# Reordering the per-engine programs of the mixing stage in a 2-layer hybrid decoder kernel

## The chip, the cores and the metric

The kernel runs on one core of a Trainium2 chip. The metric is the device time of one execution in microseconds (us). Each of the engines takes its instructions strictly in the order in which the program gives them: PE (TensorE) multiplies, DVE (VectorE) and ACT (ScalarE) work element by element, POOL (GpSimd) does some element work, SP (SyncE) issues the weight transfers. Engines are tied together by semaphores alone: an instruction waits until a semaphore has reached a value, and everything behind it on its engine waits too.

## The reference

Two decoder layers are computed for 320 tokens: one prompt of 256 and eight continuing sequences of 8. Per layer:

```
x = x + 0.5 * SwiGLU_1(RMSNorm(x))
h = RMSNorm(x);  P = h @ w_in            # 26 column tiles of 128
o = concat[RWKV7(P_rw), RGLRU(P_rg), GatedDeltaNet(P_gdn), GLA(P_gla)]
x = x + o @ w_out
x = x + 0.5 * SwiGLU_2(RMSNorm(x))
```

After the last layer comes a final RMSNorm. The four mixers are recurrences: RWKV7 and the gated delta net need, per 64-token chunk and head, a triangular inverse, decayed key and query products and a running state; GLA needs scores decayed per channel; RG-LRU is a short convolution, two gates and a linear scan. The output is y for all tokens and the new states. All of it is float32.

## The kernel before

**Tiling.** Tokens lie along the free axis (320 columns), features on the 128 partitions. A float32 product is made of three products of split operands (`three`, lines 453 to 457): high by high, high by low, low by high. A weight unit (128 x 1024) is loaded by SP, ACT writes its high part (`split_hi`, line 1053), DVE subtracts to get the low part (`split_lo`, line 1408), and PE then uses it in 24 matmuls of 320 columns (`tile_mm`, line 462). The FFNs are loops over such units.

**The mixing stage.** Between the two FFNs of a layer stand the 26 input tiles. PE's list (lines 973 to 1043) puts small matmuls of the mixers between the tiles: `rw_products` (line 611, 64x128 products of RWKV), `rw_rows` (line 630, transposes), ten steps `inverse_t` and `inverse_y` (lines 730 and 740) for each of two triangular inverses by doubling, and so on. Tile 9 is cut in two halves by `half_tile`, with `rw_products` in its middle. `recurrences` (line 763) then walks the four chunks.

**The order of the work** is written out by hand, one list per engine. DVE's is at lines 1907 to 2034: `evac(m)` reads tile m's result out of PSUM, `ahead(m)` is `split_lo` of the unit that tile m + 4 uses, `inverse(g, l)` (line 1777) merges a level of an inverse and transposes it for PE's next `inverse_t`, `gdn_conv(j)` is a four-tap convolution. `rw_masks` (line 1542) reads the results of `rw_products` and must be done before `rw_rows`. ACT's list is at lines 1155 to 1294: `ahead(m)` there is `split_hi`, which waits until PE has finished with the slot (`slot_free`), and `inverse_t` (line 1138) copies a product that PE's `inverse_y` needs. So PE waits for `XY0`, given by DVE's `inverse(0, l)`, ahead of `inverse_t`, and for `T0`, given by ACT, ahead of `inverse_y`. POOL does `masked` (line 2131) as soon as DVE has evacuated tile 25.

Of the kernel before, what the change touches and what calls it, by code (L numbers as in the profile page):

```python
# [16 lines left out]
ACT = mybir.ActivationFunctionType  # L17
# [156 lines left out]
def program(nc, xT, wts, par, cst, sin, mst, yT, sout, mout):  # L174
    with ExitStack() as ctx:  # L175
# [181 lines left out]
        S = {}  # L357
# [90 lines left out]
        def _(pe):  # L448
# [141 lines left out]
            def rw_sums(layer):  # L590
                on(pe, layer, "sg")
                on(pe, layer, "kk_sq")
                for p in range(2):
                    ins = pe.matmul(ps[:, 4 + p, 0:TOK], C("hones"), rsq[:, p, :], start=True, stop=True)
                put(ins, "kk_sum")
# [363 lines left out]
            def out_part(layer, n):  # L959
# [5 lines left out]
                for m in range(3):  # L965
# [4 lines left out]
                    if n == 3:  # L970
                        ins.then_inc(unit_used.sem, 1)

            between = {4: lambda l: lora(l), 5: lambda l: (rw_sums(l), gla_gate(l)), 10: lambda l: rw_rows(l), 11: lambda l: (inverse_t(l, 0, 1), gdn_decay(l), rk_sums(l)),
                       12: lambda l: inverse_y(l, 0, 1), 13: lambda l: (inverse_t(l, 0, 2), gdn_base(l)),
                       14: lambda l: inverse_y(l, 0, 2), 15: lambda l: (inverse_t(l, 0, 3), gdn_sums(l)),
                       16: lambda l: inverse_y(l, 0, 3), 17: lambda l: (inverse_t(l, 0, 4), gdn_beta(l)),
# [1 line left out]
            for layer in range(DEPTH):  # L978
                ffn(layer, 0)
                norm_tiles(layer, IN0, 1)  # L980
                for m in range(RING, T_Z):
                    if m == 9:
                        half_tile(layer, m, 0)
                        rw_products(layer)
                        half_tile(layer, m, 1)
                        continue
                    on(pe, layer, in_read, m - 1 if m >= RING + 2 else m - 3)
                    tile_mm(layer, IN0 + m, m % 2)
                    if m in between:
                        between[m](layer)  # L990
# [61 lines left out]
        def _(act):  # L1052
# [55 lines left out]
            for layer in range(DEPTH):  # L1108
# [25 lines left out]
                def ahead(*ms):  # L1134
                    for m in ms:
                        split_hi(layer, IN0 + RING + m)
# [85 lines left out]
                ahead(13)  # L1222
                inverse_t(0, 2)
                ahead(14)
                ahead(15)
                act.wait_ge(S["conv"].sem, S["conv"].upto(layer))
                conv_silu(4, 6, "cq")
                act.preload_act_table_set("natural_log_exp_and_others")
                act.wait_ge(S["Gdiff"].sem, S["Gdiff"].upto(layer))
                say(act.activation(E[:], E[:], ACT.Exp), "E")  # L1230
# [56 lines left out]
                on(act, layer, "lBl")  # L1287
                st(act.activation(lkd, lkd, ACT.Exp, scale=1.0 / GLA_TAU))
                say(act.activation(lB, lB, ACT.Exp, scale=1.0 / GLA_TAU), "leB")
                inverse_t(1, 5)  # L1290
                ahead(25)
                on(act, layer, "gla_rows_mm")
# [19 lines left out]
                    say(act.activation(ysq[g][:], src, ACT.Square), f"ysq{g}")  # L1312

                r_evac("rR", RR[0], 0)
                act.wait_ge(S["rg_y"].sem, S["rg_y"].upto(layer))
                on(act, layer, "rgc_kept")
                st(act.activation(rgt[:], rr[:], ACT.Tanh, scale=4.0))
                say(act.activation(rga[:], rr[:], ACT.Exp, scale=-4.0), "rg_a")
                act.preload_act_table_set("silu_and_others")
                r_evac("rU", UU[0], 0)  # L1320
                st(act.activation(gz[:], gz[:], ACT.Silu))
# [83 lines left out]
        def _(ve):  # L1405
# [50 lines left out]
            for layer in range(DEPTH):  # L1456
# [132 lines left out]
                def gdn_decays():  # L1589
# [2 lines left out]
                    on(ve, layer, "Gb")  # L1592
                    on(ve, layer, "Gc")
                    st(tt(E[:], chunked(Gb), Gc.unsqueeze(3).broadcast_to([128, NC, 2, CH]), ALU.subtract))

                def gdn_bounds():
                    st(ts(bar, tri[:, :, 1, :], 1e30, -1e30, ALU.mult, ALU.add))
                    st.settle()
                    e_ = E[:].rearrange("q c p t -> q (c p) t")
                    st(tt(e_[:, 0:8, :], e_[:, 0:8, :], bar[:, 0, :].unsqueeze(1).broadcast_to([128, 8, CH]), ALU.min))  # L1600
                    say(tt(e_[:, 8:10, :], e_[:, 8:10, :], bar[:, 1, :].unsqueeze(1).broadcast_to([128, 2, CH]), ALU.min), "Gdiff")
                    on(ve, layer, "bPi")
                    gl = list(last_minus(Gd, Gb, True))
                    st(gl[0]); say(gl[1], "Glast")
# [186 lines left out]
                def recurrences():  # L1791
# [32 lines left out]
                                say(ve.tensor_copy(dst, src), "gM")  # L1824

                    g_r(0)
                    ahead(25)
                    g_u(0)
                    rg_root(0)
                    g_m(0)  # L1830
                    gla_chain()
                    rg_root(1)

                    g_r(1)
                    rg_root(2)
# [91 lines left out]
                evac(6)  # L1927
                rw_keys()
                rw_scaled()
                evac(7)  # L1930
                gla_floor()
                rw_rest()
                ahead(6)
                ahead(7)
                rw_reads()
                gdn_gate()
# [14 lines left out]
                gdn_conv(2)  # L1951
                evac(12)
                ahead(12)
                inverse(0, 1)
                rw_gain()
                gdn_conv(3)
                evac(13)
                ahead(13)
                gdn_conv(4)
                evac(14)  # L1960
                gdn_decays()
                inverse(0, 2)
                ahead(14)
                gdn_conv(5)
                gdn_bounds()
                evac(15)
                ahead(15)
                evac(16)
                inverse(0, 3)
                ahead(16)  # L1970
                evac(17)
                ahead(17)
                gdn_keys()
# [37 lines left out]
                ahead(24)  # L2011
                take(3)
                inverse(1, 4)
                take(4)
                gla_reads(5)
                gla_reads(6)
                gla_ends()
                evac(25)
                take(5)
                take(6)  # L2020
                inverse(1, 5)
                rg_steps()
                recurrences()
                on(ve, layer, "ysq1")
                gated(1)
# [280 lines left out]
```

## Time and profile before

| what | value |
|---|---|
| median of 3 runs | 1448.79 us |
| lowest, highest | 1445.36, 1450.51 us |
| the profiled execution's own time | 1445.36 us |
| its span, first to last instruction | 1443.6 us |
| PE busy (matmul) | 1382.2 us, 96% |
| DVE busy | 841.5 us, 58% |
| ACT busy | 746.3 us, 52% |
| POOL busy | 85.0 us, 6% |
| mean granted TensorE clock | 0.993 |

The span is the time between the first and the last instruction; 1.8 us of the execution's time lie around it. A row of the timeline gives the start, the duration, engine, line and tiles, a count of merged instructions and, in brackets, how long the engine was idle before it and what ended that. Rows with one line can be from a helper: L1412 is every `split_lo`, L1787 and L1774 are the merge and the transpose of `inverse`, L1560 and L1557 the taps of `gdn_conv`, L606 `rw_products`, L626 `rw_rows`, L737 and L745 `inverse_t` and `inverse_y`.

### The profile page before, as it was taken

Reading aid. Unit: us, or ns where it says so; the run is one execution under the profiler, and the core shown is the slowest. Engines: PE = TensorE matmul, PEld = TensorE weight load, DVE = VectorE, ACT = ScalarE, POOL = GpSimd, SP = SyncE. Lnnn points to the kernel's source line nnn. Section 1 sums busy time; section 2 is a strip of 40 time slices with the busy share of each in tenths; the row PEclk is TensorE's granted clock in tenths of the full one; section 3 lists DMA queues with packets and bytes.
Section 4 is the critical chain, followed back from the end, with each engine's and each line's share of the span. In section 5 each row is a group of like instructions: output and inputs, shape, how many; then the busy total and the mean of one; then the engine's idle time right before and its main releaser. Section 6 shows DMA issues by size and latency. Waiting matters only on the chain. (4 is left out here: it accounts for less than half of the span.)

```text
span 1443.6 us, 31520 instructions
## 1 busy us (share of the span) xinstructions
PE 1382.2 (96%) x12552; PEld 1335.4 (93%) x12552; DVE 841.5 (58%) x1302; ACT 746.3 (52%) x981; POOL 85.0 (6%) x114
## 2 busy tenths in 40 slices
PE   5999999999999999999999999999999899999997
PEld 5999999888987999999999999998888788999996
DVE  3655533897775565553375554358886657555432
ACT  6656522835345565652276564246444447655422
POOL 1000000100040100000010000010001401000000
PEclk9999999999999999999999999999999999999999
DMA  6444444312211554444454444432222034444440
GB/s 245 159 151 154 147 158 146 117 60 88 76 47 47 173 163 155 150 148 155 145 162 146 152 153 155 150 112 93 89 89 67 31 136 139 151 154 150 155 145 37
DMA packets 50766, 185.86 MB, mean 129 GB/s; under 512 B 5760, under 2 KB 6272, under 8 KB 50176
## 3 DMA queue, kind: packets, MB, share of 16 engines
q1 hardware_dynamic: 49104, 177.37, 37.9%
q10 hardware_dynamic: 1584, 7.35, 1.5%
q8 instruction: 61, 1.00, 0.3%
q14 instruction: 17, 0.14, 0.0%
HBM read 180.14 MB, written 4.56 MB: 128 GB/s over the span
## 5 line engine op out<-in xcount | busy, mean ns | idle before, releaser
L455 PE MATMUL ps<-xh,wh 128*128 128x320 f32 x1952 | 615.9, 316 | 28.3 <-DVE xl L1425 20.8
L456 PE MATMUL ps<-xl,wh 128*128 128x320 f32 x1952 | 606.3, 311 | 0.0
L457 PE MATMUL ps<-xh,wl 128*128 128x320 f32 x1952 | 606.3, 311 | 0.0
L1412 DVE TENSOR_TENSOR wl<-raw,wh 128x1024 fp32r<-128x1024 f32 x332 | 407.6, 1229 | 248.4 <-ACT wh L1058 248.0
L1058 ACT ACTIVATE wh<-raw 128x1024 fp32r<-128x1024 f32 x332 | 349.3, 1055 | 317.8 <-PE ps L457 313.7
L455 PEld LDWEIGHTS ps<-xh,wh 128*128 128x128 f32 x1952 | 369.3, 189 | 39.9 <-DVE wl L1412 18.5
L456 PEld LDWEIGHTS ps<-xl,wh 128*128 128x128 f32 x1952 | 369.7, 189 | 1.0
L457 PEld LDWEIGHTS ps<-xh,wl 128*128 128x128 f32 x1952 | 369.6, 189 | 0.0
L455 PE MATMUL ps<-hid_h,wh 128*128 (+1 forms) x704 | 217.9, 310 | 4.3 <-DVE hid_l L1447 4.3
L457 PE MATMUL ps<-hid_h,wl 128*128 (+1 forms) x704 | 217.5, 309 | 0.0
L456 PE MATMUL ps<-hid_l,wh 128*128 (+1 forms) x704 | 217.5, 309 | 0.0
L1438 DVE TENSOR_TENSOR gus<-ps,rstd 128x320 f32<-128x320 f32 x88 | 43.2, 491 | 257.4 <-PE ps L457 232.4
L455 PEld LDWEIGHTS ps<-hid_h,wh 128*128 128x128 f32 x704 | 132.1, 188 | 5.3 <-issue 5.3
L456 PEld LDWEIGHTS ps<-hid_l,wh 128*128 128x128 f32 x704 | 132.2, 188 | 0.0
L457 PEld LDWEIGHTS ps<-hid_h,wl 128*128 128x128 f32 x704 | 132.1, 188 | 0.0
L1097 ACT ACTIVATE gus<-gus 128x320 f32<-128x320 f32 x88 | 41.6, 473 | 151.9 <-DVE gus L1438 151.8
L2068 POOL TENSOR_TENSOR ar<-ar 128x320 f32<-128x320 f32 x42 | 37.4, 890 | 798.7 <-ACT ar L1078 774.1
L1101 ACT ACTIVATE hid_h<-gus 128x320 f32 x88 | 41.4, 471 | 48.8 <-DVE gus L1443 48.6
L1058 ACT ACT_TABLE_LOAD x45 | 57.7, 1283 | 2.5 <-PEq L2301 1.7
L1097 ACT ACT_TABLE_LOAD x44 | 56.5, 1283 | 0.8
L1443 DVE TENSOR_TENSOR gus<-gus 128x320 f32<-128x320 f32 x88 | 42.7, 485 | 3.9 <-ACT gus L1097 3.9
L1447 DVE TENSOR_TENSOR hid_l<-gus,hid_h 128x320 f32 x88 | 42.7, 485 | 0.0
(282 smaller groups left out, 1045.9 us busy)
## 6 DMA issues: line engine op xcount, KB each, us to landing
raw<-wts SPq DMA_DIRECT2D x332, 512.0 KB, 3.5
ms<-mst ACTq DMA_DIRECT2D x2, 1440.0 KB, 6.6
mout<-ms ACTq DMA_DIRECT2D x2, 1440.0 KB, 6.5
x<-xT SPq DMA_DIRECT2D x4, 320.0 KB, 6.4
yT<-x SPq DMA_DIRECT2D x4, 320.0 KB, 2.2
cs<-cst SPq DMA_DIRECT2D x1, 650.0 KB, 9.4
pr<-par ACTq DMA_DIRECT2D x1, 429.0 KB, 3.3
pr<-par ACTq DMA_DIRECT2D x1, 425.0 KB, 5.6
```

The costliest lines, as they stand in the source:

```text
L455: pe.matmul(out, a, rh, start=start, stop=False)
L456: pe.matmul(out, a, rl, start=False, stop=False)
L457: return pe.matmul(out, b, rh, start=False, stop=stop)
L1058: act.activation(wh[:, s, :], raw_of(layer, n), ACT.Copy).then_inc(hi_ready.sem, 1)
L1097: act.activation(gus[:, m, :], gus[:, m, :], ACT.Silu).then_inc(sil_ready.sem, 1)
L1101: act.activation(hid_h[:, at, :].rearrange("q a t -> q (a t)"), gus[:, m, :], ACT.Copy).then_inc(hh_ready.sem, 1)
L1412: tt(wl[:, s, :], raw_of(layer, n), wh[:, s, :].bitcast(F32), ALU.subtract).then_inc(lo_ready.sem, 1)
L1438: tt(gus[:, m, :], ps[:, 2 * m, 0:TOK], rstd[:], ALU.mult).then_inc(gs_ready.sem, 1)
L1443: tt(gus[:, m, :], gus[:, m, :], gus[:, 2 + m, :], ALU.mult).then_inc(act_ready.sem, 1)
L1447: tt(hid_l[:, at, :].rearrange("q a t -> q (a t)"), gus[:, m, :], hid_h[:, at, :].rearrange("q a t -> q (a t)").bitcast(F32), ALU.subtract ...
L2068: ins = gp.tensor_tensor(nsq[:, 0, :], nsq[:, 0, :], nsq[:, k, :], ALU.add)
```

## The change

Nothing is added or removed; calls are moved. On PE, tile 9 is one piece again and `rw_products` stands ahead of it, behind tile 8. On DVE, seven places of the list are written in another order, `gdn_bounds` becomes the end of `gdn_decays`, `rg_steps` comes earlier, and the last `ahead(25)` leaves `recurrences`. On ACT, `ahead(15)` goes behind a SiLU and two RG-LRU activations come earlier.

```diff
--- before.py
+++ after.py
@@ -970,7 +970,8 @@
                     if n == 3:
                         ins.then_inc(unit_used.sem, 1)
 
-            between = {4: lambda l: lora(l), 5: lambda l: (rw_sums(l), gla_gate(l)), 10: lambda l: rw_rows(l), 11: lambda l: (inverse_t(l, 0, 1), gdn_decay(l), rk_sums(l)),
+            between = {4: lambda l: lora(l), 5: lambda l: (rw_sums(l), gla_gate(l)), 8: lambda l: rw_products(l),
+                       10: lambda l: rw_rows(l), 11: lambda l: (inverse_t(l, 0, 1), gdn_decay(l), rk_sums(l)),
                        12: lambda l: inverse_y(l, 0, 1), 13: lambda l: (inverse_t(l, 0, 2), gdn_base(l)),
                        14: lambda l: inverse_y(l, 0, 2), 15: lambda l: (inverse_t(l, 0, 3), gdn_sums(l)),
                        16: lambda l: inverse_y(l, 0, 3), 17: lambda l: (inverse_t(l, 0, 4), gdn_beta(l)),
@@ -979,11 +980,6 @@
                 ffn(layer, 0)
                 norm_tiles(layer, IN0, 1)
                 for m in range(RING, T_Z):
-                    if m == 9:
-                        half_tile(layer, m, 0)
-                        rw_products(layer)
-                        half_tile(layer, m, 1)
-                        continue
                     on(pe, layer, in_read, m - 1 if m >= RING + 2 else m - 3)
                     tile_mm(layer, IN0 + m, m % 2)
                     if m in between:
@@ -1222,9 +1218,9 @@
                 ahead(13)
                 inverse_t(0, 2)
                 ahead(14)
-                ahead(15)
                 act.wait_ge(S["conv"].sem, S["conv"].upto(layer))
                 conv_silu(4, 6, "cq")
+                ahead(15)
                 act.preload_act_table_set("natural_log_exp_and_others")
                 act.wait_ge(S["Gdiff"].sem, S["Gdiff"].upto(layer))
                 say(act.activation(E[:], E[:], ACT.Exp), "E")
@@ -1287,6 +1283,10 @@
                 on(act, layer, "lBl")
                 st(act.activation(lkd, lkd, ACT.Exp, scale=1.0 / GLA_TAU))
                 say(act.activation(lB, lB, ACT.Exp, scale=1.0 / GLA_TAU), "leB")
+                act.wait_ge(S["rg_y"].sem, S["rg_y"].upto(layer))
+                on(act, layer, "rgc_kept")
+                st(act.activation(rgt[:], rr[:], ACT.Tanh, scale=4.0))
+                say(act.activation(rga[:], rr[:], ACT.Exp, scale=-4.0), "rg_a")
                 inverse_t(1, 5)
                 ahead(25)
                 on(act, layer, "gla_rows_mm")
@@ -1312,10 +1312,6 @@
                     say(act.activation(ysq[g][:], src, ACT.Square), f"ysq{g}")
 
                 r_evac("rR", RR[0], 0)
-                act.wait_ge(S["rg_y"].sem, S["rg_y"].upto(layer))
-                on(act, layer, "rgc_kept")
-                st(act.activation(rgt[:], rr[:], ACT.Tanh, scale=4.0))
-                say(act.activation(rga[:], rr[:], ACT.Exp, scale=-4.0), "rg_a")
                 act.preload_act_table_set("silu_and_others")
                 r_evac("rU", UU[0], 0)
                 st(act.activation(gz[:], gz[:], ACT.Silu))
@@ -1592,8 +1588,6 @@
                     on(ve, layer, "Gb")
                     on(ve, layer, "Gc")
                     st(tt(E[:], chunked(Gb), Gc.unsqueeze(3).broadcast_to([128, NC, 2, CH]), ALU.subtract))
-
-                def gdn_bounds():
                     st(ts(bar, tri[:, :, 1, :], 1e30, -1e30, ALU.mult, ALU.add))
                     st.settle()
                     e_ = E[:].rearrange("q c p t -> q (c p) t")
@@ -1824,12 +1818,11 @@
                                 say(ve.tensor_copy(dst, src), "gM")
 
                     g_r(0)
-                    ahead(25)
+                    rg_root(0)
                     g_u(0)
-                    rg_root(0)
+                    rg_root(1)
                     g_m(0)
                     gla_chain()
-                    rg_root(1)
 
                     g_r(1)
                     rg_root(2)
@@ -1927,10 +1920,10 @@
                 evac(6)
                 rw_keys()
                 rw_scaled()
-                evac(7)
+                ahead(6)
                 gla_floor()
                 rw_rest()
-                ahead(6)
+                evac(7)
                 ahead(7)
                 rw_reads()
                 gdn_gate()
@@ -1951,23 +1944,22 @@
                 gdn_conv(2)
                 evac(12)
                 ahead(12)
-                inverse(0, 1)
                 rw_gain()
                 gdn_conv(3)
+                inverse(0, 1)
                 evac(13)
                 ahead(13)
                 gdn_conv(4)
+                gdn_conv(5)
                 evac(14)
+                ahead(14)
                 gdn_decays()
                 inverse(0, 2)
-                ahead(14)
-                gdn_conv(5)
-                gdn_bounds()
                 evac(15)
                 ahead(15)
                 evac(16)
+                ahead(16)
                 inverse(0, 3)
-                ahead(16)
                 evac(17)
                 ahead(17)
                 gdn_keys()
@@ -2011,15 +2003,16 @@
                 ahead(24)
                 take(3)
                 inverse(1, 4)
+                rg_steps()
                 take(4)
                 gla_reads(5)
+                gla_ends()
                 gla_reads(6)
-                gla_ends()
+                take(5)
                 evac(25)
-                take(5)
                 take(6)
+                ahead(25)
                 inverse(1, 5)
-                rg_steps()
                 recurrences()
                 on(ve, layer, "ysq1")
                 gated(1)
```

The first place is DVE between tiles 12 and 13 of the first layer, where the inverse `inverse(0, 1)` (COPY_PREDICATED and STREAM_TRANSPOSE, which write into `raw`, the place of the matrices Y and X) stands. Before, from `ahead(12)` (`wl<-raw,wh`) on:

```order
L1412 TENSOR_TENSOR wl<-raw,wh 128x1024
L1787 COPY_PREDICATED raw<-cs,ps 128x640
L1774 STREAM_TRANSPOSE raw<-raw 128x640
L1540 TENSOR_TENSOR ar<-ps,ar 128x640
L1560 TENSOR_SCALAR ar<-ar,pr 128x344
L1557 SCALAR_TENSOR_TENSOR ar<-ar,pr 128x344 x3
L1471 TENSOR_TENSOR ar<-ps,rstd 128x256
```

and now:

```order
L1408 TENSOR_TENSOR wl<-raw,wh 128x1024
L1536 TENSOR_TENSOR ar<-ps,ar 128x640
L1556 TENSOR_SCALAR ar<-ar,pr 128x344
L1553 SCALAR_TENSOR_TENSOR ar<-ar,pr 128x344 x3
L1781 COPY_PREDICATED raw<-cs,ps 128x640
L1768 STREAM_TRANSPOSE raw<-raw 128x640
L1467 TENSOR_TENSOR ar<-ps,rstd 128x256
```

The product with the RWKV sums and `gdn_conv(3)` (one TENSOR_SCALAR and three further taps) stood behind the merge and its transpose and now stand ahead of them.

The second place is DVE around `inverse(0, 2)`. Before, from the evacuation of tile 14 (written with the factor of GLA's queries) on:

```order
L1479 SCALAR_TENSOR_TENSOR ar<-ps,rstd 128x320
L1591 COPY tiny<-ps 128x10
L1594 TENSOR_TENSOR ar<-ar,tiny 128x640
L1787 COPY_PREDICATED raw<-cs,ps 128x640
L1774 STREAM_TRANSPOSE raw<-raw 128x640
L1412 TENSOR_TENSOR wl<-raw,wh 128x1024
L1560 TENSOR_SCALAR ar<-ar,pr 128x344
L1557 SCALAR_TENSOR_TENSOR ar<-ar,pr 128x344 x3
L1597 TENSOR_SCALAR ar<-cs 128x128
L1600 TENSOR_TENSOR ar<-ar 128x512
L1601 TENSOR_TENSOR ar<-ar 128x128
L1586 TENSOR_TENSOR ar<-ar 128x2x256
```

and now, from `gdn_conv(5)`'s taps on:

```order
L1556 TENSOR_SCALAR ar<-ar,pr 128x344
L1553 SCALAR_TENSOR_TENSOR ar<-ar,pr 128x344 x3
L1475 SCALAR_TENSOR_TENSOR ar<-ps,rstd 128x320
L1408 TENSOR_TENSOR wl<-raw,wh 128x1024
L1587 COPY tiny<-ps 128x10
L1590 TENSOR_TENSOR ar<-ar,tiny 128x640
L1591 TENSOR_SCALAR ar<-cs 128x128
L1594 TENSOR_TENSOR ar<-ar 128x512
L1595 TENSOR_TENSOR ar<-ar 128x128
L1582 TENSOR_TENSOR ar<-ar 128x2x256
L1583 TENSOR_TENSOR ar<-ar 128x2x64
L1781 COPY_PREDICATED raw<-cs,ps 128x640
```

`gdn_conv(5)`, `ahead(14)` (`wl<-raw,wh`) and the five instructions that were `gdn_bounds` and the decay of the last token have moved ahead of the merge.

The third place is DVE at the end of the input tiles. Before, from the last takes on:

```order
L1660 COPY_PREDICATED ar<-cs,ps 128x256 x4
L1787 COPY_PREDICATED ar<-cs,ps 128x512
L1721 TENSOR_SCALAR tiny<-pr 128x2
L1724 TENSOR_TENSOR tiny<-tiny 128x2
L1727 SCALAR_TENSOR_TENSOR ar<-ar 128x640
L1729 TENSOR_SCALAR ar<-ar,tiny 128x320 x2
L1806 TENSOR_TENSOR ar<-ar,ps 128x128
L1412 TENSOR_TENSOR wl<-raw,wh 128x1024
```

and now:

```order
L1654 COPY_PREDICATED ar<-cs,ps 128x256 x2
L1477 TENSOR_TENSOR ar<-ps,rstd 128x320
L1654 COPY_PREDICATED ar<-cs,ps 128x256 x2
L1408 TENSOR_TENSOR wl<-raw,wh 128x1024
L1781 COPY_PREDICATED ar<-cs,ps 128x512
L1800 TENSOR_TENSOR ar<-ar,ps 128x128
```

The four instructions of `rg_steps` are gone from here (they stand some ten rows earlier), and `ahead(25)` has moved ahead of `inverse(1, 5)`'s merge, the COPY_PREDICATED of 512 columns.

## Rows read from the trace of the kernel before

**Rows 1.** The page, busy time: us, share of the span, instructions.
```profile
PE 1382.2 (96%) x12552; PEld 1335.4 (93%) x12552; DVE 841.5 (58%) x1302; ACT 746.3 (52%) x981; POOL 85.0 (6%) x114
```
**Rows 2.** PE's waits: line, released by: us in total, times, longest.
```profile
PE ps L455 <- DVE xl L1425: 20.8, 8, 10.5
```
**Rows 3.** Timeline of PE, first layer: start, duration, line, tiles, [idle before <- releaser].
```profile
293.82 0.39 PE L455 MATMUL ps<-xh,wh 128*128 128x320 f32 x1 [0.58 <-DVE ar L1472]
...
296.15 4.58 PE L606 MATMUL ps<-ar 64*64 64x128 f32 x80 [0.33 <-issue]
300.67 0.41 PE L455 MATMUL ps<-xh,wh 128*128 128x320 f32 x1
...
308.25 3.71 PE L626 MATMUL ps<-cs,ar 64*64 64x64 f32 x120 [2.03 <-DVE ar L1547]
...
328.01 1.38 PE L737 MATMUL ps<-raw,ar 64*64 64x64 f32 x40
...
334.59 1.38 PE L745 MATMUL ps<-raw 64*64 64x64 f32 x40 [0.37 <-ACT raw L1140]
...
340.49 1.15 PE L737 MATMUL ps<-raw,ar 64*64 64x64 f32 x32 [0.80 <-DVE raw L1774]
...
352.57 1.15 PE L737 MATMUL ps<-raw,ar 64*64 64x64 f32 x32
```
**Rows 4.** Timeline of DVE around `rw_rest`.
```profile
293.13 0.42 DVE L1471 TENSOR_TENSOR ar<-ps,rstd 128x256 f32<-128x256 f32 x1
...
293.59 0.54 DVE L1642 TENSOR_SCALAR ar<-ps,pr 128x320 f32<-128x320 f32 x1
...
294.87 0.84 DVE L1536 TENSOR_TENSOR ar<-ar 128x640 f32<-128x640 f32 x1
295.63 2.35 DVE L1412 TENSOR_TENSOR wl<-raw,wh 128x1024 fp32r<-128x1024 f32 x2
```
**Rows 5.** Timeline of DVE around `inverse(0, 1)`.
```profile
325.38 0.88 DVE L1787 COPY_PREDICATED raw<-cs,ps 128x640 f32<-128x640 uint32 x1
...
327.06 0.79 DVE L1540 TENSOR_TENSOR ar<-ps,ar 128x640 f32<-128x640 f32 x1
...
330.11 0.42 DVE L1471 TENSOR_TENSOR ar<-ps,rstd 128x256 f32<-128x256 f32 x1
```
**Rows 6.** Timeline of DVE around `inverse(0, 2)`.
```profile
333.89 1.22 DVE L1412 TENSOR_TENSOR wl<-raw,wh 128x1024 fp32r<-128x1024 f32 x1 [3.23 <-ACT wh L1058]
...
338.59 0.87 DVE L1787 COPY_PREDICATED raw<-cs,ps 128x640 f32<-128x640 uint32 x1
...
340.26 1.18 DVE L1412 TENSOR_TENSOR wl<-raw,wh 128x1024 fp32r<-128x1024 f32 x1
341.37 0.39 DVE L1560 TENSOR_SCALAR ar<-ar,pr 128x344 f32<-128x344 f32 x1
...
343.51 0.22 DVE L1597 TENSOR_SCALAR ar<-cs 128x128 f32<-128x128 f32 x1
...
345.38 0.48 DVE L1481 TENSOR_TENSOR ar<-ps,rstd 128x320 f32<-128x320 f32 x1
```
**Rows 7.** Timeline of DVE behind `inverse(0, 3)`: `ahead(16)`.
```profile
353.63 1.23 DVE L1412 TENSOR_TENSOR wl<-raw,wh 128x1024 fp32r<-128x1024 f32 x1 [3.18 <-ACT wh L1058]
```
**Rows 8.** Timeline of DVE at the last takes and `rg_steps`.
```profile
412.29 0.84 DVE L1660 COPY_PREDICATED ar<-cs,ps 128x256 f32<-128x256 uint32 x2 [1.22 <-PE ps L697]
...
420.22 0.76 DVE L1721 TENSOR_SCALAR tiny<-pr 128x2 f32<-128x2 f32 x1
...
422.62 0.28 DVE L1806 TENSOR_TENSOR ar<-ar,ps 128x128 f32<-128x128 f32 x1
```
**Rows 9.** Timeline of POOL: `masked`.
```profile
416.91 4.04 POOL L2133 TENSOR_TENSOR xs<-ar,cs 128x512 f32<-128x512 f32 x4 [1.67 <-DVE ar L1481]
```
**Rows 10.** Stretches of 3.3 us: length, busy time (instructions) of PE, PEld, DVE, ACT, POOL, granted clock, DMA.
```profile
485.50:488.80 3.30, 3.30 (x14) 3.30 (x13) 3.30 (x7) 2.88 (x8) 2.61 (x3) 0.50 0.58 192
489.00:492.30 3.30, 3.30 (x25) 3.30 (x24) 3.30 (x6) 2.85 (x6) 2.59 (x3) 1.00 0.00 0
```

## The prediction

> **What bounds the kernel now.** First the page's busy time: PE works 1382.2 us of 1443.6 [rows 1]. Its work stays the same, so only its waits can change, with the clock it runs at. Second, PE's waits: most fall at the norms (20.8 us in 8 waits), outside the change [rows 2]. Third, PE's timeline in the mixing stage, to see which waits the moved calls end, and how much slack there is where PE does not wait; the longest is 2.03 us at `rw_rows` [rows 3]. Fourth, DVE's timeline around the same places [rows 4 to 8]: DVE runs there almost without a pause, or waits for ACT, which waits for PE to free a weight slot. What is put ahead of an `inverse` on DVE therefore pushes it back by its own length, and PE's next `inverse_t` with it once the slack is gone. I work out the first layer; the second repeats it. Durations are from one execution that took 1445.36 us, 1.8 us more than its span.
>
> **rw_products ahead of tile 9.** It needs the last product of `rw_rest`, which ends at 294.87 + 0.84 = 295.71, and starts 0.44 later at 296.15 [rows 3, 4]. On DVE, `ahead(6)` now stands in front (2.35 / 2 = 1.18) and `evac(7)` no longer (293.59 - 293.13 = 0.46) [rows 4], so the product ends at 296.43 and `rw_products` starts at 296.87. Tile 8 was done at 293.82 - 0.58 = 293.24 [rows 3]: PE idles 3.6 us, where it idled 0.58 and 0.33. The products take 300.67 - 296.15 = 4.52. Then come two whole tiles, 48 matmuls, where 36 stood: those 36 ran from 300.67 to 308.25 - 2.03 = 306.22, 0.147 apart with the last one's drain [rows 3]. So PE reaches `rw_rows` at 296.87 + 4.52 + 7.06 + 0.2 for the joints = 308.6. DVE's masks release it at the same time as before, since the instructions in front of them are the same ones in another order. The wait of 2.03 disappears, but it has been paid ahead of the products: net +0.35.
>
> **inverse(0, 1) behind the bonus product and gdn_conv(3).** These take 330.11 - 327.06 = 3.05 [rows 5]. The transpose ended at 327.13 (the next DVE instruction starts some 0.07 before the end of the last), and PE started at 328.01 [rows 3] without waiting. PE follows a transpose by 0.15 (340.26 + 0.08, then 340.49) [rows 3, 6]. Now: 327.13 + 3.05 + 0.35 + 0.15 = 330.68, PE 2.67 late, of which 2.3 is a new wait. What is queued behind it is tile 14 and all after it. The earlier SiLU on ACT gives something back: the copy that PE waited 0.37 for at 334.59 [rows 3] is ready. Total +2.30.
>
> **inverse(0, 2) behind gdn_conv(5), ahead(14) and the bounds.** Conv 343.51 - 341.37 = 2.14, split 341.37 - 340.26 = 1.11, bounds with the last decay 345.38 - 343.51 = 1.87: together 5.12 [rows 6]. Against it stands that `ahead(13)` at 333.89 had waited 3.23 for ACT, and ACT for the SiLU of `gdn_conv(3)`. That convolution is now earlier by the merge and transpose it has overtaken, 327.06 - 325.38 = 1.68 [rows 5], less 0.35. So the merge moves by 5.12 - 1.33 = 3.8. PE was already waiting here (0.80 at 340.49 [rows 3]), so the total is +3.8, with a wait of some 2.3.
>
> **inverse(0, 3) behind ahead(16).** `ahead(16)` starts at 353.63 because ACT gives it late [rows 7]; merge and transpose follow it now: 353.63 + 1.11 + 1.68 + 0.08 + 0.15 = 356.65, against 352.57 [rows 3]: total +4.0 (the merge is of 512 columns here and 640 in rows 5, so this is an upper value; 3.8 is the lower).
>
> **The end of the tiles.** `rg_steps`, 422.62 - 420.22 = 2.40, now stands ahead of `take(4)`, where DVE had waited 1.22 for PE [rows 8]: between 0 and 1.2 late for the next GLA level, 0.4 taken, as `gla_reads(6)` steps back behind `gla_ends`. `ahead(25)` stands ahead of `inverse(1, 5)`, which PE needs to enter the recurrences: +1.1. Beside it runs POOL's masking, four instructions in 4.04 us from just after tile 25's evacuation [rows 9]. A DVE instruction on two columns beside them took 0.76 us and ended at 420.98, when POOL ended at 416.91 + 4.04 = 420.95 [rows 8, 9]. So `ahead(25)` may have to sit out one masking instruction, 0 to 1.0 more. The Trainium skill (SBUF — State Buffer, section "SBUF: two separate sides") states that this pair of ports is an exclusive lock, taken by a VectorE instruction with two SBUF inputs or by a GpSimd one for the whole instruction, the other one blocking fully. By that rule the term is near its upper end, +2.1 for the split; without it, 1.1. The rows agree at the one place quoted. I take 1.2 for the whole end, since PE is late by its own semaphore chain there too, bounds -0.7 (the old waits shrink by the 1.2 that `rg_steps` frees) and +3.3. In the recurrences DVE has one split less, which I bound at 0 and 0.6 and take as -0.1; the `tanh` and `exp` moved on ACT lie in its idle time and cost nothing.
>
> **The sum.** 4.0 + 1.2 - 0.1 = 5.1 per layer, 10.2 for two.
>
> **The clock.** The trace holds four stretches in which the granted clock is 0.50, 1.2 GHz instead of 2.4, each just after PE had waited: one of them follows a norm's wait [rows 10]. In 3.3 us PE then does 14 matmuls instead of 25, which loses 11 x 0.147 = 1.6 us. Waits of about 2 us are followed by one at some places and not at others (not at `rw_rows`). The change makes three waits of 2.3 to 3.6 us per layer and removes one of 2.0. If half of the six are followed by such a stretch that is 4.8 us; part of it sinks in the next wait for DVE, which is there anyway. I take 3, bounds 0 and 9.6.
>
> Together 13.2: 1445.36 + 13.2 = 1458.6 against the profiled execution, 1448.79 + 13.2 = 1462.0 against the median of the three runs shown. The profiled execution is the fastest of them, and the 5 us between the runs may themselves be such clock stretches, so I go between: 1460.
>
> **The rivals.**
> - *The clock stays high.* For it: at the 2.03 us wait in rows 3 it stayed. Against: the new waits are longer. Then +10.2, 1455.6 to 1459.0. Chance 0.26.
> - *POOL's lock and late levels at the end of the stage cost their upper bound* on top of the clock: 2 x 2.1 + 13.2 = +17.4, 1463 to 1466. For it: rows 8 and 9. Against: the split may start between two maskings. Chance 0.05.
> - *One wait only takes another's place.* DVE and PE wait for each other through ACT's splits, so a late PE could lift later waits. For it: the trade at `rw_rows`, net 0.35. Against: at 328.01 and 352.57 PE did not wait at all, so nothing is there to be traded. Within 4 us of before. Chance 0.11.
> - *Faster.* One mechanism: `rw_products` fills the hole in front of `rw_rows`, and tile 9 loses its waits of 0.58 and 0.33: 2.94 per layer, 5.9 us, 1439.5 to 1442.9. It decides when the last product of `rw_rest` is ready at tile 8's end, 293.24; rows 4 put it at 296.43, 3.2 us too late. Chance 0.06.
> - The forecast itself, order and clock together, has 0.52, its own range 1454 to 1466.
>
> **The numbers.** About 0.3% (4.3 us) is what a measurement of this kernel can tell from no change. Slower by more: 0.52 + 0.26 + 0.05 and 0.03 of the trading case = 0.86. Within: 0.08. Faster: 0.06. The range 1450 to 1467 takes in the clock rival and the lock, and leaves out the faster case and most of the trading one.
>
> **What would show it.** In the profile after, PE's timeline should show some 3.5 us idle before the products' line and none at `rw_rows`; 2.3 us before the second `inverse_t` and as much before the third, both released by DVE's transpose; no wait of `inverse_y` for ACT after the second; `ahead(25)` over 1.3 us long, and more than four stretches at clock 0.50. The prediction is wrong if PE's waits for DVE's transposes stay near 0.8 us, or if the products start within a microsecond of tile 8's end.

## The result and the profile after

The changed kernel took 1471.46 us (median of 4 runs, 1470.96 to 1472.88), the kernel before, on the same chip, 1449.3 us (1445.36 to 1450.51). The ratio is 1.016, interval 1.0138 to 1.018: slower by some 22 us. Slower was forecast, but by 11 to 13 us and at most 1467.

The profiled execution of after took 1470.14 us. Its page:

```profile
span 1468.4 us, 31518 instructions
PE 1396.1 (95%) x12552; PEld 1349.6 (92%) x12552; DVE 840.2 (57%) x1302; ACT 747.6 (51%) x981; POOL 87.7 (6%) x114
```

Against [rows 1] DVE, ACT and POOL are busy as long as before, within 3 us. PE has the same 12552 matmuls and is yet busy 13.9 us longer. So they do not only wait more, some of them also run slower. PE's waits, in total, times and longest (us), answer to [rows 2]:

```profile
PE ps L455 <- DVE xl L1421: 21.6, 10, 10.5
PE ps L737 <- DVE raw L1768: 10.3, 6, 2.7
PE ps L606 <- DVE ar L1532: 7.0, 2, 3.5
PE ps L798 <- DVE ar L1781: 6.3, 2, 3.2
```

The first was there before. The second (`inverse_t`) was 1.6 us, the fourth (entry into the recurrences) 3.1 us; the third (`rw_products`) is new, and the wait of `rw_rows`, 4.1 us in two, is gone. With the loss of that wait, the four lines' waits grew by 8.7 + 7.0 + 3.2 - 4.1 = 14.8 us. Of the 20.8 us in [rows 2], which the prediction puts at the norms, one wait of 10.5 us is PE's first, at the start of the program; it too is outside the change. PE's timeline of the first layer (start, duration, what, idle time before), beside [rows 3]:

```profile
297.50 7.29 PE L606 MATMUL ps<-ar 64*64 64x128 f32 x80 [3.49 <-DVE ar L1532]
...
311.96 3.71 PE L626 MATMUL ps<-cs,ar 64*64 64x64 f32 x120
...
334.45 2.40 PE L737 MATMUL ps<-raw,ar 64*64 64x64 f32 x40 [2.66 <-DVE raw L1768]
336.61 2.27 PE L663 MATMUL ps<-cs,ar 64*64 64x1 f32 x40
...
344.88 1.38 PE L745 MATMUL ps<-raw 64*64 64x64 f32 x40
...
352.06 1.15 PE L737 MATMUL ps<-raw,ar 64*64 64x64 f32 x32 [2.08 <-DVE raw L1768]
...
364.48 1.15 PE L737 MATMUL ps<-raw,ar 64*64 64x64 f32 x32 [0.61 <-DVE raw L1768]
```

The waits stand where they were forecast and have about the forecast length (3.49, 2.66 and 2.08 against 3.6, 2.3 and 2.3). What was not forecast is the duration of the first row: the 80 products end 7.3 us after they start, where they took 4.6. The windows say why (columns as in [rows 10], granted clock third from the right):

```profile
296.40:303.00 6.60, 5.50 (x52) 5.53 (x54) 6.43 (x13) 0.00 (x0) 2.01 (x4) 0.50 0.50 156
334.00:344.00 10.00, 9.54 (x99) 9.56 (x100) 6.15 (x12) 2.97 (x4) 0.47 (x2) 0.50 0.15 54
436.30:439.60 3.30, 3.30 (x68) 3.30 (x65) 0.80 (x2) 1.64 (x3) 0.00 (x0) 0.50 0.03 9
1016.60:1023.20 6.60, 5.25 (x50) 5.29 (x52) 6.43 (x14) 0.00 (x0) 2.01 (x4) 0.50 0.00 0
1054.20:1064.20 10.00, 9.81 (x100) 9.82 (x101) 5.89 (x12) 2.74 (x3) 0.47 (x2) 0.50 0.17 54
```

At the new wait of 3.5 us the clock falls to 0.50 (1.2 GHz) for about 6.8 us, the last 1.2 us of the wait included, and at that of 2.66 us for about 10.2 us. In the second window the matmuls of tile 14 start 0.267 us apart instead of 0.147. Ahead of the end of the program, the trace of before has four stretches of 3.4 us at 0.50, 13.7 us in all; that of after has seven, of 3.4 to 10.2 us, 47.8 us in all.

DVE in front of and behind tile 14:

```profile
329.09 0.82 DVE L1536 TENSOR_TENSOR ar<-ps,ar 128x640 f32<-128x640 f32 x1
330.41 0.40 DVE L1556 TENSOR_SCALAR ar<-ar,pr 128x344 f32<-128x344 f32 x1 [0.50 <-DVE ar L1536]
...
340.25 1.80 DVE L1553 SCALAR_TENSOR_TENSOR ar<-ar,pr 128x344 f32<-128x344 f32 x3
344.99 0.49 DVE L1475 SCALAR_TENSOR_TENSOR ar<-ps,rstd 128x320 f32<-128x320 f32 x1 [2.94 <-PE ps L457]
346.14 1.23 DVE L1408 TENSOR_TENSOR wl<-raw,wh 128x1024 fp32r<-128x1024 f32 x1 [0.66 <-ACT wh L1054]
...
350.16 0.87 DVE L1781 COPY_PREDICATED raw<-cs,ps 128x640 f32<-128x640 uint32 x1
351.06 0.84 DVE L1768 STREAM_TRANSPOSE raw<-raw 128x640 f32<-128x640 f32 x1
```

`evac(14)` waits 2.94 us for tile 14, which PE ran at the low clock; behind it, in DVE's order, come `ahead(14)`, the decays, the bounds, merge and transpose, and PE waits for the transpose at 352.06. What PE loses in the first stretch thus comes back to it as its next wait.

### The profile page after: what moved, and what is told of

It reads as the page before. It is cut to its first block and busy times, and to the rows that moved or that the text cites. A ratio compares the mean times of both kernels' runs of the same rounds, so it can differ in the third digit from the quotient of the medians.

```text
span 1468.4 us, 31518 instructions
## 1 busy us (share of the span) xinstructions
PE 1396.1 (95%) x12552; PEld 1349.6 (92%) x12552; DVE 840.2 (57%) x1302; ACT 747.6 (51%) x981; POOL 87.7 (6%) x114
## 6 DMA issues: line engine op xcount, KB each, us to landing
pr<-par ACTq DMA_DIRECT2D x1, 425.0 KB, 5.4
```

## The experiments

Two theories stood against each other. Theory 1, clock: the order of the instructions costs about what the prediction said, 10 us, and the other half of the loss is the low clock behind the new waits. Theory 2, order: DVE's later transposes cost the whole 22 us, and the low clock falls into time in which PE would wait anyway. The test is to give PE something to do in the waits. It runs matmuls whose result nobody reads; they change nothing in the order of DVE and ACT. The runs were taken on several chips, so each ratio is to executions of the kernel before on the same chip (medians 1448.8 to 1450.3 us), and so are the differences below. The last column gives the number and the total length of the stretches at clock 0.50 ahead of the program's last one, in the one execution that was profiled.

| run | median us | ratio to before (95%) | stretches, total us |
|---|---|---|---|
| after | 1471.5 | 1.016 (1.0138 to 1.018) | 7, 47.8 |
| after_fill | 1465.6 | 1.013 (1.0111 to 1.015) | 5, 17.1 |
| only_products | 1454.0 | 1.0037 (1.0022 to 1.0051) | 9, 41.0 |
| only_inverse | 1469.7 | 1.0145 (1.0127 to 1.0163) | 9, 44.4 |
| only_end | 1452.2 | 1.002 (1.001 to 1.0029) | 9, 30.7 |
| after_fill2 | 1459.3 | 1.0062 (1.0049 to 1.0075) | 8, 27.3 |
| only_inverse_fill | 1462.5 | 1.0085 (1.0072 to 1.0098) | 7, 30.7 |
| only_end_25 | 1448.9 | 0.9993 (0.9984 to 1.0002) | 5, 20.5 |
| before_fill | 1446.3 | 0.9975 (0.9965 to 0.9985) | 0 |
| only_products_fill | 1450.2 | 1.0001 (0.9992 to 1.001) | 6, 30.7 |
| after_fill_all | 1453.6 | 1.0033 (1.0021 to 1.0046) | 1, 3.4 |
| before_fill_b | 1444.9 | 0.9967 (0.9956 to 0.9979) | 0 |
| best | 1444.7 | 0.9966 (0.9955 to 0.9977) | 1, 3.4 |

### after_fill: work in the waits, one step too early

```diff
+            def fill(n):
+                for _ in range(n):
+                    pe.matmul(ps[:, 7, 0:TOK], xh[:, 0, 0:128], xh[:, 0, :], start=True, stop=True)
...
             def rw_products(layer):
+                on(pe, layer, "ra")
+                fill(22)
...
             def inverse_t(layer, g, l):
+                if g == 0 and l == 1:
+                    on(pe, layer, "rw_rows")
+                    fill(17)
+                if g == 0 and l == 2:
+                    on(pe, layer, "Gb")
+                    fill(14)
```

> The changed kernel with matmuls of no use (22, 17 and 14 of them, 0.147 us each, into a bank that is free) ahead of the three new waits of each layer: before rw_products, before inverse_t(0, 1) and before inverse_t(0, 2), so that PE works through most of each wait. What DVE and ACT do, and in what order, stays. Theory 1 (clock): about half of the 22 us is lost in the stretches at clock 0.50 behind the new waits. Then the stretches near 296, 334, 1016 and 1054 us are gone, the products take 4.5 us again instead of 7.2, the second tile behind them is at full pitch, and the time falls by 10 to 13 us to 1459 to 1462. Theory 2 (order): DVE's later transposes set the whole 22 us. Then PE merely works instead of waiting and the time stays at 1470 to 1474.

Measured: 1465.6, between the two. The places were miscounted: `inverse(0, 1)` on DVE releases `inverse_t(0, 2)`, so `inverse_t(0, 1)` has no wait, the 17 matmuls there are 2.5 us of added work per layer, and `inverse_t(0, 3)` was left with its wait of 2.55 us. The products did take 4.6 us again. The fill at the right waits is after_fill2, below.

### The parts alone

```text
 only_products: the change's lines of rw_products, ahead(6) and evac(7), on the kernel before
 only_inverse:  its lines from inverse(0, 1) to inverse(0, 3), gdn_bounds and ACT's conv_silu(4, 6, "cq")
 only_end:      its lines from rg_steps() on, with rg_root, ahead(25) and ACT's Tanh and Exp
```

> The kernel before with only rw_products moved behind tile 8, and ahead(6) and evac(7) exchanged on DVE. Theory 1 (clock): the order alone costs 0.35 us per layer at rw_rows, the stretch at clock 0.50 behind the wait of 3.5 us another 2.4 to 2.7 of the products' time, so PE is 2.7 to 3.1 us late at rw_rows and stays so, as it is PE that is late at inverse_t(0, 1) (no wait there before); the wait of 0.80 before inverse_t(0, 2) takes back up to 0.8. Together +4 to +6: 1453 to 1455. Theory 2 (order): +0.7, 1449 to 1450.5, with the products at 4.5 us.

> The kernel before with only the moves on DVE between tiles 12 and 16: inverse(0, 1) behind rw_gain and gdn_conv(3), gdn_conv(5), ahead(14) and the bounds ahead of inverse(0, 2), ahead(16) ahead of inverse(0, 3), and the SiLU ahead of ahead(15) on ACT. Theory 1 (clock): order +3.8 to +4 per layer, and stretches at 0.50 behind the two new waits that cost 2 to 4 per layer: +12 to +16, 1461 to 1465. Theory 2 (order): +8, 1457, with four or five stretches at 0.50 in all, as before.

> The kernel before with only the moves from tile 24 on: rg_steps ahead of take(4), gla_ends ahead of gla_reads(6), ahead(25) ahead of inverse(1, 5), and the Tanh and Exp of ACT ahead of the entry into the recurrences. Both theories: +1.2 to +1.8 per layer, with ahead(25) near 2.0 us long beside POOL's masking instead of 1.2; the clock adds 0 to 1.6 per layer if a stretch follows the longer wait at L798 of the kernel before's numbering. Together +2.5 to +5: 1451.5 to 1454. Rival (nothing at the end counts, since ahead(25) only changes places): within 1 us of before.

Measured: +5.1, +20.9 and +3.4 us. The first and the third are inside the expectations (of theory 1, for the first); the second exceeds both theories' numbers, and the sum of 29 exceeds the 22 of the whole change. only_inverse shows the loss with nothing else moved:

```profile
332.07 2.40 PE L737 MATMUL ps<-raw,ar 64*64 64x64 f32 x40 [2.66 <-DVE raw L1772]
334.23 2.27 PE L663 MATMUL ps<-cs,ar 64*64 64x1 f32 x40
342.81 0.49 DVE L1479 SCALAR_TENSOR_TENSOR ar<-ps,rstd 128x320 f32<-128x320 f32 x1 [3.15 <-PE ps L457]
```

The wait of 2.66 us, then half clock over the small matmuls and tile 14, then DVE waits 3.15 us at `evac(14)`, as in after. There is a second thing. The window 308.1 to 311.4, behind the old wait of 2.03 us at `rw_rows`, is at 0.50 here (the row below) and at 1.00 in the trace of before:

```profile
308.10:311.40 3.30, 3.30 (x62) 3.30 (x64) 2.46 (x5) 1.44 (x2) 0.00 (x0) 0.50 0.03 5
```

The same wait in the same place is followed by such a stretch in one run and not in another. That is one possible reason why the parts do not add up: moving the products ahead removes the wait at `rw_rows` too. No run tests it.

### after_fill2 and only_inverse_fill: the fill at the right waits

```diff
             def inverse_t(layer, g, l):
+                if g == 0 and l in (2, 3):
+                    on(pe, layer, "Gb")
+                    fill({2: 18, 3: 15}[l])
...
             def recurrences(layer):
+                on(pe, layer, in_read)
+                fill(16, 0, xl[:, 2, :])
                 on(pe, layer, "XY0")
```

(only_inverse_fill has the `inverse_t` part alone, on only_inverse; after_fill2 also has the 22 ahead of `rw_products`.)

> The changed kernel again with matmuls of no use ahead of the new waits, now at the right ones: 22 ahead of rw_products, 18 ahead of inverse_t(0, 2), 15 ahead of inverse_t(0, 3) and 16 (into bank 0) ahead of the entry into the recurrences. In the run after_fill 17 of them stood ahead of inverse_t(0, 1), where PE does not wait, so that they cost 2.5 us per layer themselves, and inverse_t(0, 3) had none. Theory 1 (clock): no stretch at 0.50 inside a layer's mixing stage; what is left is the order alone, 10 to 14 us over before: 1459 to 1463. Theory 2 (order): 1469 to 1472. Rival: the matmuls themselves delay DVE through tile 14 (evac(14) waits for PE), then the time is above 1463 though the clock is high.

> The run only_inverse (1469.7 us, +20.9) with 18 matmuls of no use ahead of inverse_t(0, 2) and 15 ahead of inverse_t(0, 3). In that run tile 14 ran at half clock and DVE waited 3.15 us for it at evac(14), so PE's loss went through DVE to PE's next wait. Theory 1 (clock, handed on through the chain PE tile 14, evac(14), inverse(0, 2), PE): with the clock high DVE does not wait at evac(14), and the moves cost the order alone, 4.5 to 6 us per layer: 1458 to 1461. Theory 2 (order): +18 to +21, 1467 to 1470.

Measured: 1459.3, the lower edge of theory 1, 9.0 us over its own runs of before, where after was 22.2 over; and 1462.5, where 12.2 of the 20.9 us are left (by theory 1's times, 1458 to 1461, it would have been 8 to 11; its trace still has two stretches of 6.8 us at the recurrences, which it did not fill). The theory of the order falls: DVE's and ACT's instructions are the same ones in the same order as in after, and 13.2 of the 22.2 us are gone. Its ranges, 1469 to 1472 and 1467 to 1470, are missed by 9.7 and 4.5 us.

### only_products_fill

The edit is the 22 matmuls ahead of `rw_products`, on only_products.

> The run only_products (+5.1 us) with 22 matmuls of no use in PE's wait of 3.5 us ahead of rw_products. Theory 1 (clock): the stretches at 0.50 near 297 and 1011 us are gone, the products take 4.5 us, and of the 5.1 us some 4.5 go: 0 to +2 over before, 1450 to 1452. Theory 2 (what PE and DVE have to wait for after the move costs the 5 us): +4 to +6.

Measured: +0.2 us, interval -0.08% to +0.10% (-1.2 to +1.5 us). So the 5.1 us of that move were clock, as far as this run can tell. The 0.35 per layer that the prediction had for its order fits, but zero would fit too.

### only_end_25: what in the end costs

```diff
                 take(6)
-                ahead(25)
                 inverse(1, 5)
...
                     g_r(0)
+                    ahead(25)
                     rg_root(0)
```

> The run only_end (+3.4 us) with ahead(25) put back into the recurrences, between g_r(0) and rg_root(0); rg_steps, gla_ends and ACT's Tanh and Exp stay moved. Theory 1 (ahead(25) is the cost: 1.2 us, and 0.75 more beside POOL's masking, where it took 1.97): the entry into the recurrences is 1.5 to 2 us earlier per layer, and the time 1448.5 to 1450. Theory 2 (rg_steps ahead of take(4) is the cost): the time stays at 1451 to 1453.

Measured: 1448.9, which is 3.4 us below only_end, or 4.9 when each is taken against its own runs of before, as theory 1 had it. The rows, first of only_end, then of only_end_25:

```profile
421.40 1.98 DVE L1412 TENSOR_TENSOR wl<-raw,wh 128x1024 fp32r<-128x1024 f32 x1
420.26 5.02 POOL L2133 TENSOR_TENSOR xs<-ar,cs 128x512 f32<-128x512 f32 x4 [2.98 <-DVE ar L1481]
424.77 0.45 PE L798 MATMUL ps<-ar 64*64 64x64 f32 x8 [3.15 <-DVE ar L1787]
```

```profile
425.64 1.22 DVE L1412 TENSOR_TENSOR wl<-raw,wh 128x1024 fp32r<-128x1024 f32 x1
424.15 0.45 PE L798 MATMUL ps<-ar 64*64 64x64 f32 x8 [1.52 <-DVE ar L1787]
```

In only_end, beside POOL's masking, `ahead(25)` takes 1.98 us and the four maskings 5.02 instead of 4.04 [rows 9]; apart from it 1.22. PE's wait halves. `rg_steps`, `gla_ends` and ACT's moves cost nothing that can be measured: the interval of 0.9993 takes in 1.

### before_fill, twice, after_fill_all and best

```diff
+            def fill_start(n): ...                  # n matmuls into bank 4
+            def fill_norm(n):
+                for _ in range(n):
+                    pe.matmul(ps[:, 0, 0:192], C("ones"), C("tri", 0, 192), start=True, stop=True)
...
                         if m == sums:
                             norm_sums(layer, which)
+                            fill_start(24)
...
             def norm_tiles(layer, base, which):
+                pe.wait_ge(x_new.sem, layer * 24 + (which - 1) * KT + 1)
+                fill_norm(2)
```

after_fill_all puts these lines on after_fill2. best puts them on only_end_25, with `fill(11, 2)` in the wait of `rw_rows` and `fill(9, 0, xl[:, 2, :])` ahead of the recurrences.

> The kernel before with 24 matmuls of no use in PE's wait of 4 us near 28 us, and 2 of them (0.34 us each, in fp32) after the first x_new at the start of each norm's tiles. The trace of before has stretches at clock 0.50 behind such waits at 31, 485, 724 and 963 us, each losing 1.6 us. Theory 1 (a stretch follows a wait because PE does nothing in it): the stretch near 31 goes, and some of the others; 1 to 5 us faster, 1443.5 to 1448. Theory 2 (the stretches follow by themselves, or the little work in the norms' waits does not suffice): within 1 us of before, 1448 to 1450.

> The kernel of the run before_fill again, on the same chip as after_fill_all and best. It was 4.1 us under before. The same is expected: 1445 to 1448, with no stretch at 0.50 ahead of the end.

> The changed kernel with the matmuls of the run after_fill2 (in the four new waits) and those of the run before_fill (24 at the start, 2 at each norm). Beside before_fill, which has no stretch at 0.50 ahead of the end, it shows the order of the changed kernel alone. The sum on record had 10.2 us for the order. Theory 1 (the steps of the order are sized right): 9 to 12 us over before_fill, 1455 to 1458. Rival (the order is worth less, and part of what after_fill2 still lost, 9 us, was stretches at other places): under 7 us over before_fill.

> A version meant to be faster than both kernels: before_fill with the moves of only_end_25 (rg_steps, gla_ends, and ACT's Tanh and Exp earlier, ahead(25) kept in the recurrences), and more matmuls of no use in the waits at rw_rows (11) and at the entry into the recurrences (9). If the moves are worth the 1.5 us that only_end_25 showed (uncertain, its interval reaches 1.0002) and the clock stays high as in before_fill, it is 1 to 2 us under before_fill: 1443 to 1446. If the moves are worth nothing it equals before_fill; if the matmuls reach past a wait it is up to 1 us slower than that.

Measured: before_fill is faster than the kernel before by 0.25% and, in the second set of runs, 0.33%: 4.1 and 5.1 us, with no stretch at 0.50 ahead of the end in either profiled execution. Where [rows 10] had 14 instructions in 3.3 us, it has 25:

```profile
485.50:488.80 3.30, 3.30 (x25) 3.30 (x24) 3.30 (x7) 2.68 (x6) 2.48 (x4) 1.00 0.04 15
```

after_fill_all is 8.7 us over before_fill_b. Both are at high clock, but for one stretch of 3.4 us, so this is about the order alone. The expected 9 to 12 is just missed from below; the rival's "under 7" does not hold. best equals before_fill_b (1444.7 and 1444.9), so the moves at the end and the further fill bring nothing that can be measured; 0.3% from work of no use in the norms' waits is what the case leaves to be had.

## Why the prediction was right and wrong

**Direction right; the order of the work near, by two misses that cancel.** The two kernels at high clock show each step by itself. Their PE timelines, before_fill_b first, then after_fill_all:

```profile
294.60 4.58 PE L621 MATMUL ps<-ar 64*64 64x128 f32 x80 [0.34 <-issue]
...
306.69 3.71 PE L641 MATMUL ps<-cs,ar 64*64 64x64 f32 x120 [2.03 <-DVE ar L1562]
...
326.45 1.38 PE L752 MATMUL ps<-raw,ar 64*64 64x64 f32 x40
...
338.93 1.15 PE L752 MATMUL ps<-raw,ar 64*64 64x64 f32 x32 [0.79 <-DVE raw L1789]
...
351.01 1.15 PE L752 MATMUL ps<-raw,ar 64*64 64x64 f32 x32
...
1125.98 0.45 PE L813 MATMUL ps<-ar 64*64 64x64 f32 x8 [1.52 <-DVE ar L1802]
...
1138.88 0.45 PE L811 MATMUL ps<-chain,ar 64*64 64x64 f32 x8 [0.98 <-DVE chain L1837]
```

```profile
295.67 4.58 PE L621 MATMUL ps<-ar 64*64 64x128 f32 x80 [0.25 <-issue]
...
307.42 3.71 PE L643 MATMUL ps<-cs,ar 64*64 64x64 f32 x120
...
329.94 1.38 PE L757 MATMUL ps<-raw,ar 64*64 64x64 f32 x40
...
336.08 1.38 PE L765 MATMUL ps<-raw 64*64 64x64 f32 x40
...
343.75 1.15 PE L757 MATMUL ps<-raw,ar 64*64 64x64 f32 x32 [0.38 <-DVE raw L1790]
356.18 1.15 PE L757 MATMUL ps<-raw,ar 64*64 64x64 f32 x32 [0.61 <-DVE raw L1790]
...
1138.69 0.45 PE L820 MATMUL ps<-ar 64*64 64x64 f32 x8 [0.71 <-issue]
```

The second reaches the mixing stage 0.5 us late in the first layer and 6.9 us late in the second, and from each difference this is taken off. The rows that decide are the first layer's; the second layer's figure follows where it is given.

- Products ahead of tile 9: +0.35 at `rw_rows` forecast, 307.42 - 306.69 - 0.5 = +0.2, second layer +0.1. The wait ahead of them was 3.49 (3.6 forecast), that at `rw_rows` is gone, as forecast.
- `inverse(0, 1)`: PE 2.67 late forecast, 329.94 - 326.45 - 0.5 = 3.0, second layer 2.8. In the first layer DVE had one more pause that the sum lacked: `gdn_conv(3)` waits 0.50 for the bonus product (the row at 330.41 of after). Before, and in the second layer of both changed kernels, it followed at once. Why it waits in that one place is left open.
- `inverse(0, 2)`: +3.8 forecast, 343.75 - 338.93 - 0.5 = 4.3, second layer 3.8. `ahead(14)`, now straight behind `evac(14)`, waits 0.66 for ACT, which the sum did not have.
- `inverse(0, 3)`: +4.0 forecast, with 3.8 as the lower value; 356.18 - 351.01 - 0.5 = 4.7, second layer 4.2. The 0.5 above is carried on.
- The end, up to the entry into the recurrences: 1.2 per layer forecast, bounds -0.7 and 3.3. only_end is +3.4, 1.7 per layer, its own clock stretches included. `ahead(25)` alone is 1.7 to 2.4 per layer, against the 1.1 plus up to 1.0 of the split's two terms, so near their upper end. The rest of the end gives back up to 0.7. In the two traces PE enters the recurrences 1138.69 - 1125.98 - 6.9 = 5.8 late in the second layer, where 5.2 was forecast. In the first it is 7.2, of which 0.7 is the fill itself, whose 16 matmuls reach past the wait, and 0.4 the one stretch at 0.50.
- Inside the recurrences: -0.1 per layer forecast, bounds 0 and -0.6. Here the sum missed. By the end of the stage the lateness has fallen from 7.2 to 6.4 and from 5.8 to 3.9, so 0.8 and 1.9 came back. One piece is the wait of 0.98 for DVE at 1138.88, which is gone in the changed order, where DVE's list has one split less there.
- Together 10.2 forecast, 8.7 measured as the difference of the medians (after_fill_all less before_fill_b), 10.8 between the two profiled executions. From `inverse(0, 1)` to the entry each step is 0.1 to 0.9 later than forecast, and the recurrences give back 0.7 and 1.8 more. That the total came out near is in part luck.

**POOL's masking.** The prediction named the Trainium skill (SBUF — State Buffer, section "SBUF: two separate sides"), by which a VectorE instruction with two SBUF inputs and a GpSimd one lock each other out for a whole instruction. The trace of only_end agrees in size: the split grew by 0.76 us and the four maskings by 0.98 us where they met; one masking alone is 4.04 / 4 = 1.01. The row that the prediction had for it was weaker evidence: the instruction on two columns reads one SBUF tensor, not two. In after a like lengthening stands at a second place, `rg_steps` beside POOL's updates. What causes it there was not tested:

```profile
424.42 1.97 DVE L1723 TENSOR_SCALAR ar<-ar,tiny 128x320 f32<-128x320 f32 x2
425.07 2.24 POOL L2113 TENSOR_TENSOR ms<-ms,ar 128x512 f32<-128x512 f32 x2
431.44 1.97 DVE L1408 TENSOR_TENSOR wl<-raw,wh 128x1024 fp32r<-128x1024 f32 x1
430.29 5.02 POOL L2126 TENSOR_TENSOR xs<-ar,cs 128x512 f32<-128x512 f32 x4 [2.98 <-DVE ar L1477]
```

Before, the pair of `TENSOR_SCALAR`, at 422.03 and away from POOL's work, took 0.68 us. At the masking, without the lock the split would have been worth 1.1, by the rule up to 2.1; the runs gave 1.7 to 2.4. The sum took a value near the lower one, which missed by up to 1.3 us per layer.

**The clock: the step that failed.** The prediction had 3 us for it, bounds 0 and 9.6. Each kernel against its own runs of before: after is +22.2 and after_fill_all +3.6, so after loses 18.6 us to the clock; the kernel before loses 5.1 (before_fill_b). The change adds 13.5 us. Three things in that term were mis-sized.

- How many: it took half of the six new waits to be followed by a stretch. Four were, those ahead of `rw_products` and `inverse_t(0, 2)` in both layers. The wait at the recurrences, which had grown to 3.15 us, was followed by one in the first layer.
- How long: it took each stretch to be as in [rows 10], 3.4 us, where PE came back to whole tiles. Behind the new waits PE comes back to the 80 small products, or to `inverse_t` and 40 matmuls of one column, and the stretches are 6.8 and 10.2 us long. Those four hold 34.1 of the 47.8 us. This is the larger error. That the small matmuls make the stretches longer was not tested. The length also differs with the same work: at the wait of 3.9 us that ends near 32 us, with whole tiles behind it, the stretch is 3.4 us in before and 6.8 in after, and behind the products of only_products it is 6.8 us in the first layer and 3.4 in the second.
- What sinks in the next wait: the prediction let part of every loss vanish there. Behind the new waits nearly all of it stays. From after_fill_all to after the lateness grows by 2.7 and 2.6 us over the products, and by 4.3 and 4.4 us between `inverse_t(0, 2)` and `inverse_y(0, 2)` (first layer: 334.45 - 329.94 = 4.5, then 344.88 - 336.08 = 8.8). That is 14.0 us, 1.4 per 3.4 us of stretch, and 0.5 and 0.2 of it sink at the next wait. Tile 14 hands it on: DVE waits 2.94 us for PE, and PE then for DVE.

The price on record, 1.6 us per 3.4 us, was near for these places: 34.1 us that after has over before would be 16 us. It is not a price for every place. The prediction read it off a stretch behind a norm [rows 10], and there the loss does sink. The lateness of before against before_fill_b grows from 2.2 to 2.6 to 3.0 us over the norms at 724 and 963 us (734.13 - 731.54, 972.87 - 969.89 at the norm's two matmuls), so a stretch there costs 0.4 us; at high clock PE waits for DVE behind the norm instead (0.44 us at 729.23 in before_fill_b). The upper bound of 9.6 allowed one stretch of 3.4 us per wait and no more.

**The rivals.** The clock staying high fell at once. The trade of waits fell as the main story; it holds at `rw_rows`, where it was in the sum, and inside the recurrences, where it was not. The faster case did not come: the products' last operand is 3.5 us late at tile 8's end, as the rows had it.

## What to carry to other kernels

Here an engine that is 96% busy paid twice for its new waits: once for the wait, and once for what the clock did behind it, and the second was the larger (13.5 against 8.7 us). So when a change adds waits of 2 us or more on PE, look at what PE runs right behind each, small matmuls or whole tiles, and who waits for that, and price a run of low clock there by what a stretch at a like place costs in the end. The same stretch cost 0.4 us behind a norm, where PE would have waited for DVE anyway, and 1.4 us per 3.4 us in the mixing stage. Such stretches also come and go between executions, so a range for their number and length has to be wide. To tell the two costs apart, let PE run matmuls nobody reads in the waits of both kernels; where the wait can't be removed, this can also be a remedy, worth 0.25 to 0.33% in the kernel before.

## What the runs showed of the hardware

- The products' 80 matmuls took a median of 414 ns each at clock 0.50 and 269 ns at 1.00; they end 7.3 and 4.6 us after they start.
- With two fp32 matmuls of 192 columns (0.92 us together) inside the wait of 2.0 us at a norm, none of the five norms was followed by a stretch at 0.50 in the four profiled executions with this fill (before_fill, before_fill_b, after_fill_all, best). Without it three of five were in that of before, and one of five in that of after.
- A stretch at 0.50 came without a wait of 2 us ahead of it. In after_fill_all there is one left, 421.6 to 425.0, and PE's longest pause in the six microseconds before it is 1.03 us, at 419.75. Its work there is small matmuls, and it was busy for 5.16 of 6.5 us:

```profile
415.00:421.50 6.50, 5.16 (x149) 4.61 (x148) 5.95 (x13) 3.05 (x5) 3.09 (x3) 1.00 0.05 16
421.70:425.00 3.30, 3.30 (x66) 3.06 (x66) 2.21 (x4) 0.00 (x0) 3.02 (x3) 0.50 0.02 5
```

- The kernel before varies by 5 to 7 us from run to run on one chip (1445.2 to 1452.1 in 17 runs). With the waits filled, before_fill_b stayed within 3 us (1443.1 to 1446.1 in 7), but the same kernel in the set before took 1442.9 to 1448.6 in 12, with mean granted clocks of 0.994 to 0.998. So the fill does not keep the clock high in every execution, and the profiled ones are among the fastest of their sets.
